# Twelve weight conversions to bf16 issued in the u and gate stages instead of in attention

## The diff under test

Of the sixteen conversions, two were issued in each of the first six head pairs of attention and four in the v stage. The two per head pair are taken out. After the change four are issued in the v stage, as before, four in the u stage (one per token window) and eight in the gate stage (two in each of the column blocks 0 to 3). The order of the list `conv` stays, so each place now converts other parts of the weights.

```diff
@@ attention, loop over the jobs of a head pair
-            if k in (8, 12) and hp < 6:
-                dst, src, key = conv.pop(0)
-                load("pool", dst, src, key, after=[jobs[k]["ptk"]])
@@ behind the v stage
-    assert not deferred and not conv
+    assert not deferred
@@ u stage, for w in range(4): for cb in range(8):
             if w == 0 and cb in (1, 5):
                 mkR(cb // 4)
+            if cb == 3:
+                dst, src, key = conv.pop(0)
+                load("pool", dst, src, key, after=[f"ya{cb}_{w}"])
@@ gate stage, for cb in range(6): for w in range(4):
             cgroup(cb, w, 4, hook=[gsteps.pop(0) for _ in range(min(4, len(gsteps)))])
+            if cb < 4 and w in (0, 2):
+                dst, src, key = conv.pop(0)
+                load("pool", dst, src, key, after=[f"mg{w}"])
@@ behind the loop over cb
+    assert not conv
```

## What the kernel has to compute

```python
h = rms_norm(x, norm_mix_pre)
z = h @ w_in                               # u | v | q | k | v_b | gate_a | gate_b
u_a, v_a, q, k, v_b, g_a, g_b = jnp.split(z, IN_SPLITS, axis=-1)
y_a = chunked_spatial_gating(gelu(u_a), gelu(v_a), w_s, b_s, ln_v_g, ln_v_b)
y_b = dilated_attention_mixture(q * q_scale, k, v_b)          # 16 heads, 3 patterns
merged = sigmoid(g_a + b_gate[0]) * (y_a @ w_a_proj) + sigmoid(g_b + b_gate[1]) * (y_b @ w_b_proj)
x = x + rms_norm(merged @ w_out, norm_mix_post)
h = rms_norm(x, norm_ffn_pre)
f = square(relu(h @ w_ff1)) @ w_ff2        # 1024 -> 4096 -> 1024
x = x + rms_norm(f, norm_ffn_post)
```

## Baseline

| | |
|---|---|
| median of 3 runs | 1245.46 us (1244.64 to 1245.69) |
| profiled execution, its own time | 1247.2 us |
| its span, slowest core (6) | 1245.7 us |
| spans of the eight cores | 1229.9 to 1245.7 us |
| TensorE busy | 1188.1 us, 95% of the span |
| VectorE, ScalarE, GpSimd busy | 45%, 44%, 12% |
| DMA queue of GpSimd | 104.87 MB, 34.8% of 16 engines |
| issues `w_bf<-w` | 16, 1 MB each, 12.3 us to landing (median) |

### Its profile

How to read it: one execution, slowest core, us unless ns; L and a number is a source line. 1 busy time by engine, 2 the same in 40 slices (tenths; PEclk the granted TensorE clock), 3 DMA queues, 4 the chain that set the end, 5 groups by cost and what they waited for, 6 DMA issues and landing times.

```text
span 1245.7 us, 23150 instructions; the slowest of 8 cores (1229.9 to 1245.7 us)
## 1 busy us (share of the span) xinstructions
PE 1188.1 (95%) x8072; PEld 607.9 (49%) x8203; DVE 565.6 (45%) x971; ACT 544.5 (44%) x910; POOL 152.5 (12%) x207
## 2 busy tenths in 40 slices
PE   6899898998998999999999999999999999999997
PEld 3455555655565445544444444444444444444443
DVE  4656666765677777833232354410461036103303
ACT  5556576665678653221212454520452045304412
POOL 2100110110000346620110000101010101010100
PEclk9999999998999999999999999999999999999999
DMA  9544963863414571082232122615363535253731
GB/s 241 145 62 81 141 114 78 152 100 77 93 36 91 102 118 36 1 186 35 43 50 44 62 107 86 246 75 203 119 230 116 212 119 214 83 227 108 267 133 68
DMA packets 37106, 146.39 MB, mean 118 GB/s; under 512 B 5120, under 2 KB 5376, under 8 KB 28288
## 3 DMA queue, kind: packets, MB, share of 16 engines
q0 software_dynamic: 21504, 104.87, 34.8%
q1 hardware_dynamic: 15488, 40.03, 10.2%
HBM read 165.85 MB, written 25.17 MB: 153 GB/s over the span
## 4 chain that ended last, share of the span: by engine, by line
PE 84%; DVE 5%; issue 5%; ACT 3%; DMA 2%; SPq 0%; DVEq 0%; ACTq 0%; POOLq 0%
PE pss L259 35%; PE psc L259 27%; PE psa L259 20%; PE psa L353 2%; DVE sb_PT L519 2%; ACT sb_Et L498 1%; DMA sb_xt<-x 1%; DVE sb_bst L624 1%; DMA sb_wqkv<-w_qkv 1%; DVE sb_vaug L362 1%; DVE sb_VT L339 0%; ACT sb_gv L622 0%; DVE sb_ybT L568 0%; SPq L268 0%; ACT sb_junk L288 0%
## 5 line engine op out<-in xcount | busy, mean ns | idle before, releaser
L498 ACT ACTIVATE sb_Et<-pss 128x1024 bf16<-128x1024 f32 x144 | 139.8, 1015 | 52.1 <-PE pss L259 36.2
L972 DVE TENSOR_TENSOR sb_hT<-sb_hT 128x512 bf16<-128x512 bf16 x128 | 50.8, 421 | 231.9 <-ACT sb_hT L970 231.9
L259 PE MATMUL psa<-sb_hT,sb_wqkv 128*128 128x512 bf16 x516 | 124.8, 382 | 15.0 <-issue 4.1
L519 DVE TENSOR_TENSOR sb_PT<-sb_Et,sb_EBh 128x512 bf16<-128x512 bf16 x208 | 84.8, 422 | 25.2 <-ACT sb_Et L498 13.3
L259 PE MATMUL pss<-sb_hT,sb_wg 128*128 128x512 bf16 x407 | 93.9, 379 | 0.5
L764 ACT ACTIVATE sb_sg<-pss,sb_bg 128x512 f32<-128x512 f32 x50 | 34.4, 687 | 137.2 <-PE pss L259 126.1
L259 PE MATMUL pss<-sb_w2b,sb_hT 128*128 128x512 bf16 x283 | 84.6, 379 | 0.3
L777 DVE SCALAR_TENSOR_TENSOR sb_sg<-sb_sg,psc 128x512 f32<-128x512 f32 x50 | 34.4, 688 | 109.1 <-PE psc L259 108.8
L259 PEld LDWEIGHTS psa<-sb_hT,sb_wqkv 128*128 128x128 bf16 x552 | 49.1, 98 | 66.9 <-issue 16.2
L259 PE MATMUL pss<-sb_h2T,sb_w1b 128*128 128x512 bf16 x342 | 78.7, 379 | 0.5
L259 PE MATMUL psc<-sb_PT,sb_vaug 128*128 128x128 bf16 (+1 forms) x752 | 67.9, 232 | 0.3 <-DVE sb_PT L519 0.3
(11 more groups left out here) (201 smaller groups left out, 1934.8 us busy)
## 6 DMA issues: line engine op xcount, KB each, us to landing
sb_w1b<-w_bf POOLq DMA_DIRECT2D x23, 1024.0 KB, 7.0
sb_mgw<-w_bf POOLq DMA_DIRECT2D x21, 1024.0 KB, 6.7
sb_w2b<-w_bf POOLq DMA_DIRECT2D x18, 1024.0 KB, 6.8
w_bf<-w POOLq DMA_DIRECT2D x16, 1024.0 KB, 12.3
sb_xt<-x SPq DMA_DIRECT2D x16, 512.0 KB, 12.1
sb_denbc<-sb_lden SPq DMA_DIRECT2D x64, 128.0 KB, 6.6
sb_xo<-x SPq DMA_DIRECT2D x16, 512.0 KB, 4.4
sb_wqkv<-w_qkv POOLq DMA_DIRECT2D x24, 256.0 KB, 12.9
```

The costliest lines, as they stand in the source:

```text
L259: S.op("pe", lambda e: e.matmul(out, lhsT=lhsT, rhs=rhs, start=start, stop=stop, skip_group_check=True), reads=reads, writes=writes, signa ...
L498: S.op("act", lambda en: en.activation(out=e[:], in_=pS[:], func=AF.Exp), reads=[], writes=sk + [ek])
L519: S.op("dve", lambda en, h=h, eb2=eb2: en.tensor_tensor(out=v3(pt)[:, h, :].rearrange("p (a q) -> p a q", q=256), in0=v3(e)[:, h, :].rearr ...
L972: S.op("dve", lambda e, fb=fb: e.tensor_tensor(out=hid[:, fb, :], in0=hid[:, fb, :], in1=hid[:, fb, :], op=ALU.mult), reads=[], writes=[f" ...
```

## Expected

TensorE sets the pace in attention and the slowest core, core 6, sets the time. Giving back 8 us there, with u and gate stages costing about 0: 1245.5 - 8 = 1237.5 us, range 1230 to 1247.

## Measured

New time over old: 0.9931, so faster.

The kernel with the change takes 1236.61 us (median of four runs, 1236.28 to 1236.85) against 1245.58 us; the ratio is 0.9931 with a 95% interval of 0.9919 to 0.9943. Some executions of a kernel end later, whatever the kernel, with the cores of one die at a lower clock; no time in this document is taken from them. The 9.0 us come from the slow cores.

A forecast was written before the change was run, and what follows sets the result against it.

The forecast's parts named there:

- The main cause: In attention, TensorE's instructions arrive late behind bulk traffic, and the stall then costs clock as well; 8 us given back.
- the term: Attention without the twelve conversions: about half of the 15.8 us between core 6 and core 5 given back, 8 us.
- The half: Only about half of 15.8 us in attention, since stalls may move to another core or remain behind loads that stay.
- 10.2 us of issue waits: Core 6 in attention: TensorE waited 4.6 + 3.3 + 2.3 us for instructions, with no engine or data to wait for.
- the 0.69 behind the longest stall: Granted clock on core 6 in attention, in the stretch of the 3.3 us stall at 148 us; read as stall costing clock.
- The gate stage at no cost: Eight conversions moved there cost about 0: TensorE wants instructions slowly, DMA share is mostly 0.29, two fit per column block.
- The slower end: First gate blocks: conversions meet gate and output weights, which land late; about 1251 us; slower by over 0.2% had chance 0.12.

## Afterwards

### Why the prediction was right

**The main cause.** The forecast was 1237.5 us, because TensorE's instructions arrived late behind the conversions in attention; 1236.6 us was measured, and the cause holds. With transfers of the same form put back into attention alone, all else as after the change, the kernel was as slow as before (ratio 1.002). With all conversions left in attention but cut into quarters and spread, it took 1236.5 us. The cost was therefore neither the bytes nor a wait for the conversions. Refills of TensorE's 16 KB code blocks started up to 10.9 us late before the change and up to 1.8 us late after it. Before, after and in three runs with other transfers in attention (twelve extra ones, quarters, eighths), 12 refills of attention were over 8 us late and every one cost TensorE time; of 769 that were under 6 us late, one did.

**What a refill waits behind.** The conversions' packets are 32 KB and take 2.4 to 5.7 us each in this trace; while they fill the DMA engines (share 1.01 in the five microseconds around the end of the longest stall), refills start late. The page "DMA: Bandwidth & Descriptors" of the Trainium skill (Queues, rings and completion order) says that a DMA engine takes turns between queues and changes only when a whole packet is through. A run with each conversion issued as eight transfers in packets of 8 KB (1.0 us) agrees in part: the greatest lateness fell from 10.9 to 7.9 us, though the issue of the eight was also stretched over 3.9 us. But 10.9 us is more than the longest packet, and the median hardly moved (3.7 to 3.4 us), so one packet does not account for the delay; what a refill waited for beyond it was not settled. The Trainium skill's page "Runtime: NRT & Kernel Launch" (Instruction fetch mechanics) has code refilled in 16 KB blocks, at a cost mostly hidden. The block size agrees with the trace, and the cost is hidden here up to about 6 us of lateness, and above 8 us not at all.

**Why the slowest core and not all.** The prediction compared core 6 (1245.7 us) with core 5 (1229.9 us, no stall) and took the difference as what was to be had. That reading holds. In attention core 6 lost 13.7 us against the kernel after, the other slow cores (0, 3 and 4) 6.7 to 8.6 us, and core 5 nothing. After the change all cores need the same 1170.8 to 1171.1 us from the start of attention to the end.

**The size of the term: near, partly by luck.** The prediction gave back 8 of the 15.8 us between the two cores, because stalls might move to another core or stay behind other loads; the time fell by 9.0. But no stall moved or stayed: after the change no core has a gap put down to issue of over 0.2 us, and core 6 got back all of its 13.7 us. What the total did not get back was, but for 0.3 us, lost before attention, where nothing was changed: in the profiled executions core 6 began attention 2.7 us later after the change than before, and the last core to begin now ends last. The half was right for a reason that the prediction did not give.

**What the stalls were worth.** The prediction counted 10.2 us of issue waits on core 6. About 3 us of them are 17 gaps of up to 0.2 us that are there after the change too, most likely missing records. The real stalls were 3.3 + 2.1 + 1.7 = 7.1 us. The other part was the clock, as the prediction had read it from the 0.69 behind the longest stall. The granted clock fell to half, 1.2 instead of 2.4 GHz, for 3.4 us at 152 us and for 6.8 us at 285 us, 0.3 and 1.4 us behind the end of a stall. A third time of 3.4 us at 384 us has no late refill ahead of it, and a like one stands at 370 us on core 2 of the run with spread quarters, so it is not shown to come from the conversions. Together 13.6 us at half speed cost about 6.8 us, and 7.1 + 6.8 is the 13.7 us lost, within 0.2.

**The gate stage at no cost.** Right: TensorE stayed busy 29.84 and 29.89 of 30 us there. The reason was that two conversions per column block fit before the next weights. They did, but with less room than a DMA share of 0.29 suggests. The share went to 1.03, and the gate weights landed after 17.6 to 19.6 us in the median, and 29.5 us at most, instead of about 5, while a column block lasts 27.6 us. The slower end that the prediction named, late gate weights at 1251 us, did not come. It is what more traffic brings: with the moved conversions doubled the kernel took 1343 us, as TensorE waited 83.5 us for gate weights.

### What to carry to other kernels

When one core's TensorE has gaps that wait for nothing, in the middle of a run of equal small matmuls, look for large transfers in flight a few microseconds before: its code may be late. To see what a change gave back and where, line up two traces by the number of weight loads done. Put large transfers where matmuls are long and code is used up slowly, or cut them into short pieces and spread them; a piece per step in attention gained as much here as moving them, without filling another stage. Before filling a quiet stage, read its DMA share and the landing times of the loads that it needs, the slowest one too, and not only TensorE's idle time.

### What the runs showed of the hardware

- A DRAM-to-DRAM conversion of 1 MB (2 MB read) is two packets of 32 KB on each of 16 DMA engines, 3.9 us each in the median. Two per 27.6 us, beside about 1 MB of gate weights, held the DMA share at 1.03 with only 125 GB/s moved; GB/s alone did not tell that the engines were full.
- A refill of TensorE's code is 16 KB and takes 0.9 to 2.3 us in attention. It came every 5 to 17 us there, about every 10 in the median, and about every 25 us in the gate stage.
- In or behind four of the stalls for code, of 1.8 to 3.3 us, the granted clock fell to half for 3.4 to 10.2 us (cores 3, 4 and 6 of the kernel before); behind others, of 1.5 to 1.9 us, it did not. On core 4 a stall of 3.2 us and 10.2 us at half the clock cost 7.1 us together.
- With full DMA engines the damage is not proportional: 12 more transfers in attention cost 11 us against the kernel after, 24 cost about 47 us and pushed 128 KB transfers from 2.3 us (median) to over 40 us at worst; 12 more in the u and gate stages cost 106 us.
